# All projections of the first block's normed input by three passes of split operands, with the residual read a second time

## The edit

The gates of the three branches, `na_in` and `xa_q` go by the three passes that retention used. The remainder of the normed input stays in place of `x` (`x_round`), so `x` is loaded again for the residual. The gate and output tiles of `na_out` and `xa_out` come in pairs. The 96 modulation tiles are spread as 32, 12, 20, 20 and 12 over `ret_out`, `na_in`, `na_out`, `xa_out` and `mix_out` (before: 32, 24, 20, 20). VectorE no longer adds the parts back into `h`.

```diff
-ADA_FIRST = [12, 36, 54, 76]
+ADA_FIRST = [12, 36, 48, 70, 86]
...
-    if number in (RET_OUT, NA_IN):
-        return (KT if number == RET_OUT else 6) * [True, False, True, False, False, False]
-    return 4 * [True, False, True, False, True, False, False, False]
+    return (KT * [True, False, True, False, False, False], 12 * [True, False], 4 * [True, False, True, False, True, False, False, False],
+            4 * [True, False, True, False, True, False, False, False],
+            2 * [True, False, True, False, True, False, True, False, False, False])[number]
...
-    steps = [KT * [4], 12 * [2], 4 * [2, 3], 4 * [2, 3]]
+    steps = [KT * [4], 12 * [1], 4 * [2, 3], 4 * [2, 3], 2 * [1, 1, 1, 3]]
...
+SPLIT_FIRST = {"ret_qk": 0, "ret_v": 8, "ret_gate": 16, "ret_out": 24, "na_in": 32, "na_out": 44, "xa_q": 52, "xa_out": 56}
...
+        x_round = nc.alloc_sbuf_tensor_at("x_round", [P, KT, ALL], F32R, offset=x_at)
...
-        first_rest, first_low = pair(0, KT, SEQ)
+        window_parts = arena_round[:, 10240:10240 + SPLITS * 2 * HALF * P].rearrange("p (s b n) -> p s b n", s=SPLITS, b=2)
...
         def branch_pe(pe, tag, K, rhs):
-            for m in range(KT):
-                for b, (what, kk, r) in enumerate((("gate", KT, hs), ("y", K, rhs))):
...
+            def gate(m):
+                if m >= 4:
+                    pe.wait_ge(*gated.at(tag, m - 4))
+                ret_tile_pe(pe, (2 * m) % 8, SPLIT_FIRST[tag] + m).then_inc(*streamed.on(tag, "gate", m, 0))
+
+            def output(m):
...
+            together = 1 if tag == "ret_out" else 2
+            for m in range(0, KT, together):
+                for n in range(m, m + together):
+                    gate(n)
+                for n in range(m, m + together):
+                    output(n)
...
         def branch_act(act, tag, done):
+            ahead = 1 if tag == "ret_out" else 2
             for m in range(KT):
                 act.wait_ge(*streamed.at(tag, "gate", m, 0))
                 if m >= 2:
                     act.wait_ge(*fused.at(tag, m - 2, "y"))
                 nc.scalar.activation(tmp[:, m % 2, :], ps[:, (2 * m) % 8, :], ACT.Sigmoid).then_inc(*gated.on(tag, m))
+                if done <= m + ahead < KT:
+                    ret_high_act(act, SPLIT_FIRST[tag] + m + ahead)
...
         def ret_high_act(act, q):
-            c, a = q // 2, (q % 2) * HALF * P
+            c, a = halves_of_split[q] // 2, (halves_of_split[q] % 2) * HALF * P
             act.wait_ge(loaded[c % RING], 16 * (c // RING + 1))
-            if q >= SPLITS and q - SPLITS not in range(RET_GATE - SPLITS, RET_GATE):
+            stage_, own, _ = ret_place(q)
+            if own >= SPLITS or stage_ in ("ret_v", "ret_out", "xa_out"):
                 act.wait_ge(*ret_used(q - SPLITS))
             nc.scalar.activation(ret_parts(q)[0], ring[:, c % RING, a:a + HALF * P], ACT.Copy).then_inc(ret_high_split, 1)
...
+        def ret_tile_pe(pe, bank, q):
+            pe.wait_ge(ret_low_split, q + 1)
+            for k in range(KT):
+                ret_product(pe, bank, q, k, "high", k == 0, False)
+                mm = ret_product(pe, bank, q, k, "low", False, k == KT - 1)
+            return mm
+
+        def ret_tiles_pe(pe, tag, count):
+            for m in range(count):
+                if m >= 8:
+                    pe.wait_ge(*moved_at(tag, m - 8))
+                ret_tile_pe(pe, m % 8, SPLIT_FIRST[tag] + m).then_inc(*streamed.on(tag, m, 0))
+
+        def ret_tiles_act(act, tag, count, done, store):
+            for m in range(count):
+                if done <= m + SPLITS < count:
+                    ret_high_act(act, SPLIT_FIRST[tag] + m + SPLITS)
+                if m % 2 == 0:
+                    act.wait_ge(*streamed.at(tag, m, 0))
+                    ...
...
+            def first_block_used(n):                                     # the queue, before it loads chunk n + 3
+                split = [q for q, half in enumerate(halves_of_split) if half // 2 == n]
+                if split:
+                    sp.wait_ge(ret_low_split, split[-1] + 1)
+                elif 2 * n not in tile_of:
+                    sp.wait_ge(*streamed.at("chunk", n))
+                if 2 * n + 1 in tile_of:
+                    sp.wait_ge(*modulated.at(tile_of[2 * n + 1]))
...                                                                      # GpSimd
+            pool.wait_ge(*streamed.at("xa_out", "gate", KT - 1, 0))
+            for n in range(4):
+                nc.gpsimd.dma_start(x[:, 2 * n:2 * n + 2, 0:SEQ], ins["xT"][:, 2 * n:2 * n + 2, :]).then_inc(x_again[n], 16)
...                                                                      # ScalarE
             act.wait_ge(conditions_loaded, 16)
             nc.scalar.activation(c_rows, c_rows, ACT.Silu).then_inc(*act_moved.on("silu_c"))
-            begin()
-            branch_act(act, "ret_out")
+            ret_high_act(act, SPLIT_FIRST["ret_out"])
+            begin()
+            branch_act(act, "ret_out", 1)
+            ret_high_act(act, SPLIT_FIRST["na_in"])
             begin()
-            run_plain(act, 0, "na_in")
+            for q in (1, 2):
+                ret_high_act(act, SPLIT_FIRST["na_in"] + q)
+            ret_tiles_act(act, "na_in", 12, SPLITS, na_store)
...
+            for q in range(SPLITS):
+                ret_high_act(act, SPLIT_FIRST["xa_q"] + q)
             run_values(act, 0, "xa_v")
             begin()
-            run_plain(act, 0, "xa_q")
+            ret_tiles_act(act, "xa_q", 4, SPLITS, to_tiles(xa_q))
+            for q in range(2):
+                ret_high_act(act, SPLIT_FIRST["xa_out"] + q)
...                                                                      # VectorE
-                if m == 7:
-                    dve.wait_ge(*streamed.at("ret_gate", 7, 0))
-                    for k in range(KT):
-                        nc.vector.tensor_tensor(h[:, k, 0:SEQ], h_round[:, k, 0:SEQ].bitcast(F32), first_low[:, k, :].bitcast(F32), ALU.add)\
-                            .then_inc(*fused.on("h again", k))
...
             for m in range(KT):
+                for t in ada_tiles(MIX_OUT, m):
+                    modulate(dve, t)
                 dve.wait_ge(*streamed.at("mix_out", m, 0))
+                dve.wait_ge(x_again[m // 2], 16)
                 nc.vector.tensor_tensor(x[:, m, 0:SEQ], x[:, m, 0:SEQ], ps[:, m, :], ALU.add).then_inc(*dve_moved.on("mix_out", m))
```

More of the change, by code:

```diff
@@ L65 @@
 SPLIT_HALVES = OUT2_HALVES + FFN_HALVES
-RET_V, RET_GATE, RET_HALVES = KT, 2 * KT, 3 * KT
 MOE_ROWS = P + 16 * 16 + 4
@@ L135, in repeated @@
         s.n = n0 + step * trips
-RET_OUT, NA_IN, NA_OUT, XA_OUT = range(4)
-ADA_FIRST = [12, 36, 54, 76]
+RET_OUT, NA_IN, NA_OUT, XA_OUT, MIX_OUT = range(5)
+ADA_FIRST = [12, 36, 48, 70, 86]
 def ada_pattern(number):
-    if number in (RET_OUT, NA_IN):
-        return (KT if number == RET_OUT else 6) * [True, False, True, False, False, False]
-    return 4 * [True, False, True, False, True, False, False, False]
+    return (KT * [True, False, True, False, False, False], 12 * [True, False], 4 * [True, False, True, False, True, False, False, False],
+            4 * [True, False, True, False, True, False, False, False],
+            2 * [True, False, True, False, True, False, True, False, False, False])[number]
 def ada_tiles(number, m=None):
-    steps = [KT * [4], 12 * [2], 4 * [2, 3], 4 * [2, 3]]
+    steps = [KT * [4], 12 * [1], 4 * [2, 3], 4 * [2, 3], 2 * [1, 1, 1, 3]]
     first = sum(sum(s) for s in steps[:number])
@@ L158, in ada_tiles, with split_halves, own @@
     return range(first, first + steps[number][m])
+SPLIT_FIRST = {"ret_qk": 0, "ret_v": 8, "ret_gate": 16, "ret_out": 24, "na_in": 32, "na_out": 44, "xa_q": 52, "xa_out": 56}
+def split_halves():
+    def own(number, wanted):
+        at = [j for j, weights in enumerate(ada_pattern(number)) if weights]
+        return [2 * ADA_FIRST[number] + at[n] for n in wanted]
+    pairs = [n for n in range(12) if n % 3 < 2]
+    return [*range(24), *own(RET_OUT, range(0, 16, 2)), *own(NA_IN, range(12)), *own(NA_OUT, pairs), *range(136, 140),
+            *own(XA_OUT, pairs)]
 def ada_halves():
@@ L174, in __init__ @@
         self.block = self.taken = 0
-        self.skip = set(ada_halves())
+        self.skip = {*ada_halves(), *split_halves()}
+        self.pass_others()
     def step(self, count):
@@ L179, in step, with pass_others @@
         self.block += count
+        self.pass_others()
+    def pass_others(self):
         while self.block % HALF_CHUNK == 0 and self.block // HALF_CHUNK in self.skip:
@@ L201, in program @@
         ring = sb("ring", RING, CHUNK)
+        x_at = nc.sbuf_base
         x = sb("x", KT, ALL)
@@ L356, in program @@
         conditions_loaded = sem("conditions_loaded")
+        x_again = [sem(f"x_again{n}") for n in range(4)]
         context_loaded = sem("context_loaded")
@@ L561, in hs @@
             return h[:, k, c0:c0 + cn]
```

(122 more changed lines are left out.)

## The program it belongs to

```python
def _rmsnorm(x, g):
    xf = x.astype(jnp.float32)
    y = xf * lax.rsqrt(jnp.mean(xf * xf, axis=-1, keepdims=True) + RMS_EPS)
    return (y * g.astype(jnp.float32)).astype(x.dtype)

def first_block(x, mem, g_mix, w_in, ...):
    h = _rmsnorm(x, g_mix[l])
    rq, rk, rv, rg, nq, nk, nv, xq, gate_logits = jnp.split(h @ w_in[l], split_points, axis=-1)
    y_ret = _retention_branch(rq, rk, rv, rg, ...)             # ends in (silu(rg) * y) @ w_ret_o
    y_na = _neighbourhood_attention(nq, nk, nv, na_rpb[l]) @ w_na_o[l]
    y_xa = _memory_cross_attention(xq, _rmsnorm(mem, g_mem[l]), w_mem_kv[l]) @ w_xa_o[l]
    g_ret, g_na, g_xa = jnp.split(jax.nn.sigmoid(gate_logits), N_BRANCHES, axis=-1)
    x = x + (g_ret * y_ret + g_na * y_na + g_xa * y_xa) @ w_out[l]
    x = x + _hierarchical_moe(_rmsnorm(x, g_ffn[l]), ...)
    return _rmsnorm(x, g_final)

def second_block(x, c, ctx, c_ctx, w_ada, b_ada, ...):        # two layers
    mod = (silu_c @ w_ada[l] + b_ada[l])[:, None, :]           # and mod_c from c_ctx
    ...
```

## The kernel as it stood

| | before |
|---|---|
| time, median of 3 runs | 3509.98 us |
| the profiled execution's own time | 3501.65 us |
| its span | 3499.8 us |
| TensorE busy | 3262.0 us (93%) |
| VectorE busy | 1395.9 us (40%) |
| ScalarE busy | 916.1 us (26%) |
| GpSimd busy | 734.7 us (21%) |
| mean granted TensorE clock | 0.972 |

### One profiled run, no edit

One profiled execution on the slowest core, in us unless ns is written; L12 is line 12 of the kernel. 1 busy time (PEld: TensorE's weight loads), 2 busy tenths in 40 slices (PEclk: granted clock), 3 DMA queues, 4 the chain that ended last, 5 costly groups with the idle time before them and its releaser, 6 DMA issues.

```text
span 3499.8 us, 33256 instructions
## 1 busy us (share of the span) xinstructions
PE 3262.0 (93%) x12218; PEld 2077.1 (59%) x12218; DVE 1395.9 (40%) x1983; ACT 916.1 (26%) x1591; POOL 734.7 (21%) x444
## 2 busy tenths in 40 slices
PE   7999989997999999799899989999989999889997
PEld 6554454443444444455555768888864655558886
DVE  3567765353000000407678461111142567641113
ACT  4220130201101010203456332222131246532322
POOL 3120020000000000101235412323210033434442
PEclk9999999998999999899999999999999999989999
DMA  4125605151898888310111111112102101112221
GB/s 186 48 96 220 233 17 199 65 185 76 289 328 321 325 322 315 112 59 25 28 36 38 61 37 60 60 60 72 60 37 80 37 22 43 51 60 96 96 89 56
DMA packets 68407, 402.13 MB, mean 115 GB/s; under 512 B 8736, under 2 KB 10144, under 8 KB 26320
## 3 DMA queue, kind: packets, MB, share of 16 engines
q1 hardware_dynamic: 58752, 364.16, 29.5%
q0 software_dynamic: 9552, 36.64, 2.7%
HBM read 369.04 MB, written 16.25 MB: 110 GB/s over the span
## 4 chain that ended last, share of the span: by engine, by line
PE 79%; DVE 9%; DMA 4%; issue 4%; ACT 2%; POOL 1%; DVEq 0%; SPq 0%; ACTq 0%; POOLq 0%
PE ps L663 11%; PE ps L1700 9%; PE ps L1702 9%; PE ps L1701 9%; PE ps L781 8%; PE ps L2303 7%; PE ps L1232 6%; DMA ring<-in_stream 4%; DVE work L485 3%; PE ps L2318 3%; PE ps L1218 3%; PE ps L1197 2%; PE ps L692 1%; PE ps L2206 1%; PE ps L1736 1%
## 5 line engine op out<-in xcount | busy, mean ns | idle before, releaser
L1701 PE MATMUL ps<-arena_round 128*128 128x512 f32 (+1 forms) x1584 | 541.3, 354 | 0.0
L2146 POOL TENSOR_TENSOR arena_round<-ring,arena_round 128x1024 fp32r<-128x1024 f32 x148 | 355.5, 2404 | 716.3 <-ACT arena_round L1954 716.0
L1700 PE MATMUL ps<-h_round,arena_round 128*128 128x512 f32 (+1 forms) x1056 | 378.8, 359 | 13.1 <-DVE arena_round L597 12.9
L2303 PE MATMUL ps<-ring,arena 128*128 128x512 f32 x736 | 332.3, 600 | 11.6 <-DMA ring<-in_stream 9.0
L1702 PE MATMUL ps<-h_round,arena_round 128*128 128x512 f32 (+1 forms) x1056 | 335.8, 360 | 0.0
L663 PE MATMUL ps<-h,ring 128*128 128x512 f32 (+1 forms) x928 | 331.0, 519 | 4.4 <-DVE mods L828 3.3
L1701 PEld LDWEIGHTS ps<-arena_round 128*128 128x128 f32 x1584 | 298.7, 189 | 44.2
L1232 PE MATMUL ps<-work,arena 128*128 128x512 f32 (+1 forms) x560 | 272.7, 574 | 14.1 <-ACT work L1285 13.9
L663 PEld LDWEIGHTS ps<-h,ring 128*128 128x128 f32 x928 | 176.1, 190 | 159.8 <-issue 151.7
L1700 PE MATMUL ps<-arena_round 128*128 128x512 f32 x720 | 258.9, 360 | 8.5 <-DVE h_round L1869 4.5
L1218 PE MATMUL ps<-arena_round 128*128 128x512 f32 (+2 forms) x504 | 247.0, 563 | 6.3 <-ACT arena_round L1260 6.3
(11 more groups left out here) (322 smaller groups left out, 4458.4 us busy)
## 6 DMA issues: line engine op xcount, KB each, us to landing
ring<-in_stream SPq DMA_DIRECT2D x324, 1024.0 KB, 4.9
y_rows<-arena POOLq DMA_DIRECT2D x23, 512.0 KB, 8.0
arena<-arena SPq DMA_DIRECT2D x72, 96.0 KB, 2.2
arena<-arena SPq DMA_DIRECT2D x24, 192.0 KB, 3.0
x<-in_xT SPq DMA_DIRECT2D x4, 512.0 KB, 5.9
h_rows<-arena POOLq DMA_DIRECT2D x4, 512.0 KB, 3.7
arena<-in_trig POOLq DMA_DIRECT2D x2, 1024.0 KB, 5.6
arena<-arena SPq DMA_DIRECT2D x16, 128.0 KB, 2.4
```

The lines of the kernel that those rows point to most:

```text
L1700: pe.matmul(ps[:, banks[pi], 0:cn], wh, high[:, c0:c0 + cn], start=start, stop=False)
L1701: pe.matmul(ps[:, banks[pi], 0:cn], wh, low[:, c0:c0 + cn], start=False, stop=False)
L2146: nc.gpsimd.tensor_tensor(w_low[:, s, :], ring[:, c % RING, a:a + HALF * P], w_high[:, s, :].bitcast(F32), ALU.subtract).then_inc(low_spli ...
L2303: mm = pe.matmul(ps[:, bank, :], unit_h[:, k, :], w, start=(k == 0), stop=(k == KT - 1))
```

## Timing with the edit

Change in run time: +0.82%.

The changed kernel takes 3536.62 us (median of 4 runs, 3533.48 to 3539.93) against 3509.99 us before: 26.6 us more, a ratio of 1.0082 with a 95% interval of 1.0069 to 1.0096. It is slower; the prediction had 3494 us and a range up to 3513.

The account below looks back on a forecast made before the run. TensorE was taken to bound all five touched stages. Savings of 53 us less 18 (attention branches), 10 (retention), 4 (memory query) and 5 (starts, moved tiles) left 16 us net: 3494 us, range 3470 to 3513.

Parts of the forecast that it names:

- three passes save 0.17 us per product: Gate, neighbourhood and memory-query products: 320 converted from 0.86 to 0.69 us each, some 53 us saved if TensorE never waits.
- the second gate of a pair waits for a slot freed only as the pair ends: Two attention branches: 8.4 us from freed slot to usable weights against 5.5 us per tile, 18 us of waiting in both.
- a wait costs its own length: Attention branches: waits counted as 3 us each, three per branch, with products still priced at three passes of 0.229 us.
- starts of stages and the twelve tiles in the output projection cost 5 us: Stage starts and the output projection, which takes over twelve modulation tiles: 5 us lost together.
- the retention branch pays 5 us ahead of its first gate tile and 5 us inside: Retention branch: 5 us for three loads per 12.4 us, 5 us before the first gate, whose split follows the last SiLU.
- the memory query pays 4 us for its split: Memory query: its split holds up ScalarE until a chunk of the value stage is freed, 4 us.
- the time could end near 3550 us by 4 us more of waiting in each step: Strongest opposing case: later loads in both kinds of branch, 14 steps, some 56 us; slower by over 0.3% had chance 0.08.

## Afterwards

### Why the prediction was wrong

It forecast 16 us less and the kernel became 26.6 us slower. The main cause is the two attention branches: each was forecast some 2 us shorter and became 14.8 and 13.4 us longer, 28 of the 34 us between the two profiled executions. The converted gate tiles wait for their weights, TensorE's clock is halved for some matmuls after each wait, and VectorE ends late. With only the order of the stream and of VectorE's modulation tiles changed in these two branches, the same conversion took 3492.29 us, 44.3 us less than the change and 0.54% less than the kernel before. VectorE's order alone gave 21.8 us of that, and the other place of the output weights in the stream, on top of it, 22.6 us.

- *That three passes save 0.17 us per product, some 53 us in all if TensorE never waits.* Right but for a slip in the product (320 x 0.17 is 54.4). A pass keeps its 0.23 us in the kernel after at full clock; the neighbourhood projection, which waits little, fell from 84.0 to 71.3 us (16 forecast). Reordered, the two branches take 76.5 and 75.4 instead of 84.5 us.
- *That the second gate of a pair waits for a slot freed only as the pair ends, 3 us three times per branch.* The mechanism was right and the size too small. The waits are 4.1, 4.2 and 4.3 us in the neighbourhood branch, 12.5 us instead of 9. The slot alone costs 2.8 us; the other 1.3 us come from VectorE, which frees the slot 0.4 us late and is in a modulation when GpSimd wants to subtract (3.2 instead of 2.35 us). With VectorE's tiles moved ahead, the waits were 2.7 to 2.9 us.
- *That a wait costs its own length.* This is the step that failed most. Behind each wait of about 4 us, at once or within the first passes, TensorE's granted clock falls to 0.50, a pass takes 0.43 instead of 0.23 us, and the stretch up to the next wait or the end of the branch is 1.5 to 2.5 us longer than at full clock. In the neighbourhood branch 64 gate products at 0.70 us and 32 output products at 0.86 us are 72 us; the waits are 12.5 and the gap at the end 6.6 us. Most of the other 8 of the 99.3 us is slow clock: 5.2 us behind the three waits, and 1.7 us at the branch's start, which follows neighbourhood attention's slow end. In the memory branch 5.6 us stand behind the three waits. The prediction named the granted clock of 1.00 and then used prices at full clock for a stage that it expected to stand still. The Trainium skill's page "TensorE: Matmul & The Clock Gate" ("HAM oscillation — how this bites in real kernels") describes this: a kernel that waits for loads at every tile restarts every tile cold. The trace agrees, with 0.43 against 0.23 us per pass.
- *That starts of stages and the twelve tiles in the output projection cost 5 us.* The ends of the two branches were left out. With outputs in pairs the last two output tiles are 3.4 us apart, and VectorE does three modulation tiles (6.9 us) between them (before, the outputs were 10.3 us apart), so the next stage starts 6.6 us after TensorE's last matmul (1.9 before): 9.5 us for both. With plain f32 gates this gap stayed at 6.6 us; with four of five tiles done early it was 2.1 us. The output projection itself cost 3.2 us, some 2 of them because it starts at a granted clock of 0.51 behind the memory branch's gap.
- *That the retention branch pays 5 us ahead of its first gate tile and 5 us inside, and so stays about even.* The gap is 6.2 us (0.9 before) and the waits inside sum to 6.6 us, near enough, but the first tiles behind the gap run at 0.50, and the stage became 6.0 us longer. With only the first split moved behind the sixth SiLU the gap was gone, the clock 1.00, and the kernel took 3528.78 us, 7.8 us less.
- *That the memory query pays 4 us for its split.* Right in size: from the end of the values to the end of the query TensorE took 27.2 us where it took 28.8, 1.6 us less, and 1.4 less was forecast. Only part of the cost is waiting, as forecast (3.0 us ahead of the query, 1.1 before); the rest is its first tile at a granted clock of about 0.6. The keys lost the gain again, since they start at 0.58 behind the neighbourhood branch's gap, so keys, values and query together moved by 0.1 us.
- *That the time could end near 3550 us by 4 us more of waiting in each step.* The right side, by another road: in the two attention branches the waits were 1 us longer than forecast, and clock and ends did the rest.

Neighbourhood attention grew by 4.0 us, at a granted clock of 0.62 near its end. With plain gates in the two attention branches it came back to 77.6 us; in the three other runs, which keep the split of the first gate tile beside its end, it took 78.5 to 81.1 us. In each of these the subtraction (2.35 us) meets one step of VectorE that TensorE waits for, which takes 1.3 instead of 0.3 us. So the split there is the likely cause; how the lower clock follows from it is not shown.

### What to carry to other kernels

When a stage goes from plain weights to weights that two more engines prepare, the path from a freed ring slot to a usable operand grows (here by 3.4 us to over 8 us) while the time per tile shrinks, so follow for each tile which earlier chunk held its slot, and when that chunk's last user ends. Put what is released late (weights of the last tiles of a group) into a slot whose next tenant is not needed soon. Price a wait of TensorE of several microseconds with the slow matmuls behind it, and look at what the other engines still have to do when its last matmul of a stage ends.

### What the runs showed of the hardware that was not expected

- A wait of 4.1 us costs TensorE its clock for the matmuls that follow: 0.43 us per pass until it is back at 0.23 us. After waits of 2.7 to 2.9 us, with VectorE's tiles moved ahead, the clock fell in some cases and in others not: the stretches that followed took 18.3 us at a granted clock of 1.00 or 19.85 us at 0.91. Waits of 0.6 to 1.4 us in the retention branch left it at 1.00 once the long gap ahead was gone.
- GpSimd's subtraction and VectorE's multiply with two SBUF inputs stretch each other: the subtraction took up to 3.4 us instead of 2.35, and the multiply up to 3.5 us instead of 1.22. Over the whole kernel the modulation went from a mean of 1.234 to 1.401 us.
